# Hybrid decoder layer on eight cores: the first main tile's attention and output run beside the sample's recurrence and attention

## The edit

The sample gets places in SBUF of its own (`mixT_s`, `pT_s`, `yn_s`, `hc_s`, `st_s`, its rotary scratch) and PSUM banks 0 to 3; `M0` uses banks 4 to 7 for its projections, attention and output. The places in the prologue are renumbered: projections of `M0` at k = 8 to 15, the sample's recurrence at 16 to 27, the attention of `M0` at 20 to 31, the sample's attention at 35 to 46, the norm, output projection, residual and layer norm of `M0` at 24 to 47, and the sample's norm and output at 47 to 57, after which the next tile's projection follows at once. The sample's elementwise operations are done on the four channel groups together instead of one by one. The order of GpSimd's loads changes: the q, k and v columns of `w_in` and the rotary table come ahead of the sample's input and the gate columns, the next tile's inputs (`xT_load`) ahead of all but two of the eight `gu_cast`, and the second norm's vectors go last. The diff, cut to its core (left out are the same renamings of banks and buffers elsewhere, and the waits that go with them):

```diff
 
-Q_STATE, Q_XR, Q_XE, Q_CONV, Q_XB, Q_GATE, Q_ACTS, Q_NEG, Q_ROOT, Q_REC, Q_Y = 8, 10, 11, (12, 12, 13, 13), 14, 15, 16, 17, 18, 19, 20
-Q_MIXL, Q_SSQ, Q_CO, Q_LO = 22, 23, 24, 25
+Q_M0 = 8
 Q_TAIL = 16
-Q_QKV = 22
-Q_KT = 26
-Q_ATT = 28
+Q_STATE, Q_XR, Q_XE, Q_CONV, Q_XB, Q_GATE, Q_ACTS, Q_NEG, Q_ROOT, Q_REC, Q_Y = 16, 17, 18, (19, 19, 20, 20), 21, 22, 23, 24, 25, 26, 27
+Q_M0ATT = 20
+Q_M0MIX, Q_M0ADD, Q_M0SUM, Q_M0YN, Q_M0MT = 24, 26, 31, 32, 33
+Q_M0OUT = (36, 39, 42, 45)
+Q_QKV = 28
+Q_MIXL, Q_SSQ, Q_CO, Q_LO = 28, 29, 30, 31
+Q_KT = 33
+Q_ATT = 35
 Q_DIV = Q_ATT + 11
-Q_RMS, Q_YN, Q_MT, Q_OUT = 42, 43, 44, 46
-Q_M0MIX, Q_M0ADD, Q_M0SUM, Q_M0VAR = 48, 49, 50, 51
-Q_LN_ROOT, Q_LN_ADD, Q_HB, Q_HT = 50, 51, 52, 53
-Q_M0 = 26
-Q_M0ATT = 42
-NSIDE = 55
+Q_RMS, Q_YN, Q_MT, Q_OUT = 47, 48, 49, 51
+Q_LN_ROOT, Q_LN_ADD, Q_HB, Q_HT = 53, 54, 55, 56
+NSIDE = 58
 ATT_AT = 22
...
 
-    kcb = hidT[:, 13:17, :].rearrange("p a b -> p (a b)").rearrange("p (b c) -> p b c", c=128)
+    kcb = hs_sb[:, :, :].rearrange("p a b -> p (a b)").rearrange("p (b c) -> p b c", c=128)
     vaugc = hidT[:, 17:22, :].rearrange("p a b -> p (a b)")[:, 0:(NB + 1) * 130].rearrange("p (b j d) -> p b j d", j=2, d=65)
-    qT_s = mixT[:, 0:4, 64:64 + NS]
-    kT_s = mixT[:, 4, 64:64 + NS]
+    qT_s = wdn_f[:, 1856:1984].bitcast(BF16).rearrange("p (c q) -> p c q", q=NS)
+    kT_s = wdn_f[:, 1984:2016].bitcast(BF16)
+    mixT_s = hidT[:, 16, :].rearrange("p (k n) -> p k n", n=NS)
+    pT_s = gg_sb[:, :, :].rearrange("p a b -> p (a b)").bitcast(BF16).rearrange("p (r x) -> p r x", r=4)
+    rot_smp = h1T[:, 0:5, :].rearrange("p a b -> p (a b)").bitcast(F32)
+    yn_s = h1T[:, 0, :]
+    hc_s = h1T[:, 1:3, :].rearrange("p a b -> p (a b)")
+    st_s = h1T[:, 5, 0:64].bitcast(F32)
+    rstd_s = h1T[:, 5, 64:96].bitcast(F32)
+    bnst_s = h1T[:, 5, 96:120].bitcast(F32).rearrange("p (a b) -> p a b", b=6)
+    xe_flat = xe_sb[:, :, :].rearrange("p a b -> p (a b)")
+    smp_xc = wdn_f[:, 0:448].rearrange("p (c n) -> p c n", n=112)[:, :, 48:112]
+    smp_x0, smp_y0, smp_y1 = (wdn_f[:, o:o + 256].rearrange("p (c n) -> p c n", n=NS) for o in (448, 704, 960))
+    smp_xb = wdn_f[:, 1216:1344].bitcast(BF16).rearrange("p (c n) -> p c n", n=NS)
+    smp_g = gg_sb[:, 0, 0:256].rearrange("p (c n) -> p c n", n=NS)
     kTc = xh[:, 1, 1, :].bitcast(BF16)
...
     def xr_ps(T, c):
-        return ps[4][:, 64 * c:64 * c + 64] if T == SMP else ps[bank_xr(T, c)][:, :]
+        return ps[0][:, 64 * c:64 * c + 64] if T == SMP else ps[bank_xr(T, c)][:, :]
 
     def gt_ps(T, c):
-        return ps[5][:, 64 * c:64 * c + 64] if T == SMP else ps[bank_gt(T, c)][:, :]
+        return ps[1][:, 64 * c:64 * c + 64] if T == SMP else ps[bank_gt(T, c)][:, :]
 
     def r_ps(T, c):
-        return ps[6][:, 64 * c:64 * c + 64] if T == SMP else ps[6 if is_pfx(T) else 4 if T > M0 else 2][:, :]
+        return ps[2][:, 64 * c:64 * c + 64] if T == SMP else ps[6 if is_pfx(T) else 4 if T > M0 else 2][:, :]
 
     def i_ps(T, c):
-        return ps[7][:, 64 * c:64 * c + 64] if T == SMP else ps[7 if is_pfx(T) else 5 if T > M0 else 3][:, :]
+        return ps[3][:, 64 * c:64 * c + 64] if T == SMP else ps[7 if is_pfx(T) else 5 if T > M0 else 3][:, :]
 
     def ssq_ps(T):
-        return ps[5][0:NS, 0:8] if T == SMP else ps[2 if T == M0 else 4][:, 0:8]
+        return ps[1][0:NS, 0:8] if T == SMP else ps[4][:, 0:8]
 
     def bank_q(T, s):
-        return 4 if T == SMP else 2 * (s % 2) if T == M0 else 4 + 2 * (s % 2)
+        return 0 if T == SMP else 4 + 2 * (s % 2)
 
     def bank_kv(T, s):
-        return 5 if T == T0 or is_pfx(T) else 6 if T == SMP else 1 + 2 * (s % 2) if T == M0 else 5 + 2 * (s % 2)
+        return 5 if T == T0 or is_pfx(T) else 2 if T == SMP else 5 + 2 * (s % 2)
 
     def bank_qkt(T, s):
         if is_pfx(T):
             return 0
         if T > M0:
             return s if s < 2 else s + 2
-        return 2 * (s % 2) if T == M0 else 4 if T == SMP else 5
+        return 4 + 2 * (s % 2) if T == M0 else 0 if T == SMP else 5
 
...
             for s in range(4):
-                if k == Q_M0 + 4 * s:
-                    if s < 2:
-                        pe.wait_ge(*l_a[M0, 2 * s + 1, "GE"])
-                    else:
+                if k == Q_M0 + 2 * s:
+                    if s == 0:
+                        pe.wait_ge(*c_wq.all())
+                    if s >= 2:
                         pe.wait_ge(*q_a[M0, s - 2, "KTC"])
                         pe.wait_ge(*q_v[M0, s - 2, "BV"])
                     qkv_proj(M0, s, True)
-                if k == Q_M0 + 4 * s + 2:
+            for s in range(4):
+                if k == Q_M0 + 2 * s + 2:
                     qk_transposes(M0, s, True)
+            for s in range(4):
+                if k == Q_M0MT:
+                    mix_transposes(M0, s)
+                if k == Q_M0OUT[s]:
+                    out_rows(M0, s)
             i = k - Q_M0ATT
...
                 pe.wait_ge(*(l_a[M0, 2, "XE"], l_v[M0, 3, "C3"], l_a[M0, 3, "TR"], l_a[M0, 3, "TI"])[c])
+                if c == 0:
+                    pe.wait_ge(*c_wg.all())
                 proj_fm(M0, c, 512 + c * 128, gt_ps(M0, c), "GT")
             for k in range(4 * NU, NSIDE):
                 side(k)
-            for s in range(4):
-                mix_transposes(M0, s)
 
...
 
+        def out_rows(n, s):
+            _, nsub, nt = n_of(n)
+            if s == 0:
+                if n <= M0:
+                    pe.wait_ge(*c_wout.all())
+                pe.wait_ge(*l_a[n, 3, "MIX"])
+            pe.wait_ge(*a_a[n, nsub - 1 if s == 0 else s, "MTC"])
+            for dh in range(2):
+                if s >= 2:
+                    pe.wait_ge(*o_v[n, s - 2, dh, "H"])
+                bank = ps[bank_out(n, 2 * s + dh)]
+                for c in range(8):
+                    m = pe.matmul(bank[0:nt, :], mix_of(n, c, s * nt, nt), w_out_sb[:, c, dh * 512:(dh + 1) * 512],
+                                  start=c == 0, stop=c == 7)
+                m.then_inc(*o_p.tick(n, s, dh, "Y"))
+
         def out_proj(n):
-            _, nsub, nt = n_of(n)
-            if n == SMP:
-                pe.wait_ge(*c_wout.all())
-            pe.wait_ge(*l_a[n, 3, "MIX"])
-            for s in range(nsub):
-                pe.wait_ge(*a_a[n, nsub - 1 if s == 0 else s, "MTC"])
-                for dh in range(2):
-                    if s >= 2:
-                        pe.wait_ge(*o_v[n, s - 2, dh, "H"])
-                    bank = ps[bank_out(n, 2 * s + dh)]
-                    for c in range(8):
-                        m = pe.matmul(bank[0:nt, :], mixT[:, c, s * nt:(s + 1) * nt], w_out_sb[:, c, dh * 512:(dh + 1) * 512],
-                                      start=c == 0, stop=c == 7)
-                    m.then_inc(*o_p.tick(n, s, dh, "Y"))
+            for s in range(n_of(n)[1]):
+                out_rows(n, s)
 
...
         front()
-        out_proj(M0)
         proj(M0 + 1, M0)
...
                 ve.wait_ge(*q_v[PX + T, 3, "ROT"])
+            if T == T0:
+                ve.wait_ge(*q_v[M0, 3, "ROT"])
+                ve.wait_ge(*q_p[M0, 3, "QKT"])
+            if T == M0 and s:
+                ve.wait_ge(*q_v[M0, s - 1, "ROT"])
             if q:
...
                     sq_add(M0, c)
-            if k == Q_M0VAR:
+            if k == Q_M0SUM:
                 rstd_in(M0)
+                norm_var(M0)
+            if k == Q_M0YN:
+                norms(M0)
+            for s in range(4):
+                if k == Q_M0OUT[s] + 1:
+                    h_evac(M0, s)
+                    ln_stats(M0, s, 1)
+                    ln_mul(M0, s, 1, OFF_L1G)
+                if k == Q_RMS:
+                    ln_add(M0, s, 1, OFF_L1B)
             if k == Q_LN_ADD:
                 ln_add(T, 0, 1, OFF_L1B)
             for s in range(4):
-                if k == Q_M0 + 4 * s + 1:
+                if k == Q_M0 + 2 * s + 1:
                     qkv(M0, s, s + 1, True)
...
         def smp_step(t):
-            for c in range(4):
-                sl = slot_of(SMP, c)
-                prev = hcar_s[:, c, :] if t == 0 else sl.y1[:, (t - 1) * 16:t * 16]
-                tm = sl.x0[:, t * 16:(t + 1) * 16]
-                if t == 0:
-                    ve.wait_ge(*l_a[SMP, c, "EA"])
-                    ve.wait_ge(*l_v[SMP, c, "U2"])
-                else:
-                    ve.wait_ge(*s_v[c, t - 1, "HA"])
-                ve.tensor_tensor(tm, sl.y0[:, t * 16:(t + 1) * 16], prev, ALU.mult).then_inc(*s_v.tick(c, t, "HM"))
-            for c in range(4):
-                sl = slot_of(SMP, c)
-                ve.wait_ge(*s_v[c, t, "HM"])
-                cur = sl.y1[:, t * 16:(t + 1) * 16]
-                ve.tensor_tensor(cur, cur, sl.x0[:, t * 16:(t + 1) * 16], ALU.add).then_inc(
-                    *(s_v.tick(c, t, "HA") if t < 3 else l_v.tick(SMP, c, "SC")))
+            prev = hcar_s if t == 0 else smp_y1[:, :, (t - 1) * 16:t * 16]
```

(136 more changed lines are left out.)

111 lines of the change are left out of this document (57 added, 54 removed).

## The computation

```python
def decoder_layer(x, positions, conv_hist, lru_h0, k_buf, v_buf, ...):
    z = jnp.einsum('bsd,de->bse', x, w_in) + b_in
    xr, gate, q, k, v = jnp.split(z, SPLITS, axis=-1)          # 512, 512, 512, 128, 128 columns
    x_ext = jnp.concatenate([conv_hist.astype(xr.dtype), xr], axis=1)
    xc = causal_conv(x_ext, conv_w, conv_b)                    # width 4
    lru_out, lru_last = rg_lru(xc, lru_h0, w_a, b_a, w_x, b_x, lru_lambda)   # h = a*h + u along time
    y_lru = jax.nn.gelu(gate) * lru_out
    q = rope(q.reshape(bsz, seq, N_HEADS, HEAD_DIM), positions)
    k = rope(k.reshape(bsz, seq, N_KV_HEADS, HEAD_DIM), positions)
    if k_buf is None:
        y_attn = swa_banded(q, k, v, sinks)                    # window 128, sinks
    else:
        y_attn, new_k, new_v = swa_with_buffer(q, k, v, k_buf, v_buf, sinks, positions)
    mixed = jnp.concatenate([rms_norm(y_lru, g_lru), rms_norm(y_attn, g_attn)], axis=-1)
    y_mix = jnp.einsum('bse,ed->bsd', mixed, w_out) + b_out
    h1 = layer_norm(ALPHA * x + y_mix, ln1_g, ln1_b)
    hid = jax.nn.silu(jnp.einsum('bsd,df->bsf', h1, w_gate)) * jnp.einsum('bsd,df->bsf', h1, w_up)
    ffn = jnp.einsum('bsf,fd->bsd', hid, w_down)
    h2 = layer_norm(ALPHA * h1 + ffn, ln2_g, ln2_b)
    return h2, new_conv, lru_last, new_k, new_v
```

## Where the time went without the edit

| | us |
|---|---|
| Median of 3 runs, slowest core | 1692.19 (1691.25 to 1693.72) |
| The profiled execution | 1695.05 |
| Span of its slowest core, from first to last instruction | 1693.5 |
| TensorE matmul busy in the span | 1507.1 (89%) |
| VectorE busy | 1177.8 (70%) |
| ScalarE busy | 852.3 (50%) |

### Profiler output for the unedited kernel

The page is one execution under the profiler, slowest core; times in us unless marked ns, Lnnn a source line. Parts: engine busy times, 40 slices in busy tenths (PEclk is TensorE's granted clock), DMA queues, the critical chain, the costliest instruction groups (busy, mean ns, idle before and its releaser), DMA issues.

```text
span 1693.5 us, 27374 instructions; the slowest of 8 cores (1678.8 to 1693.5 us)
## 1 busy us (share of the span) xinstructions
PE 1507.1 (89%) x8233; PEld 705.7 (42%) x8233; DVE 1177.8 (70%) x2281; ACT 852.3 (50%) x1454; POOL 74.3 (4%) x86
## 2 busy tenths in 40 slices
PE   4556678989999999999999999899999999979995
PEld 1223334434543454444543454345444444334532
DVE  2786755666886688768796788768876889673316
ACT  3844345851685257643675168525763466523100
POOL 4021000000000000000000000000000000000000
PEclk9777789999999999999999999999999999988998
DMA  9999994576167625855267615761475437623655
GB/s 149 198 116 130 140 118 116 158 201 134 36 191 219 147 49 154 234 159 94 87 196 204 129 39 179 225 147 28 144 226 160 87 100 209 188 70 100 181 162 181
DMA packets 99143, 245.04 MB, mean 145 GB/s; under 512 B 16340, under 2 KB 35924, under 8 KB 98264
## 3 DMA queue, kind: packets, MB, share of 16 engines
q1 hardware_dynamic: 65720, 182.22, 34.7%
q0 software_dynamic: 33280, 61.07, 25.7%
HBM read 252.47 MB, written 37.10 MB: 171 GB/s over the span
## 4 chain that ended last, share of the span: by engine, by line
PE 64%; DMA 12%; DVE 9%; issue 7%; ACT 6%; another core or an unknown queue 1%; DVEq 1%; SPq 1%; POOL 0%; ACTq 0%; POOLq 0%
PE ps L726 14%; PE ps L741 13%; PE ps L433 10%; PE ps L764 9%; DMA wgu<-wgu_b 5%; DMA hidT<-xpreT 5%; PE ps L479 3%; PE ps L807 3%; PE ps L483 2%; PE ps L789 2%; DMA wdn<-wdn_b 1%; DMA w_in_sb<-w_in 1%; DVE xh L1258 1%; ACT pg_sb L1079 1%; DVE pg_sb L1663 1%
## 5 line engine op out<-in xcount | busy, mean ns | idle before, releaser
L726 PE MATMUL ps<-h1T,wgu 128*128 128x512 bf16 x1408 | 340.6, 382 | 18.8 <-DMA wgu<-wgu_b 16.4
L741 PE MATMUL ps<-h1T,wgu 128*128 128x512 bf16 x1408 | 338.3, 380 | 9.9 <-DVE hidT L1629 9.9
L764 PE MATMUL ps<-wdn,hidT 128*128 128x512 bf16 x1232 | 282.9, 379 | 7.1 <-DVE hidT L1629 4.3
L1629 DVE TENSOR_TENSOR hidT<-hs_sb,ps 128x512 bf16<-128x512 f32 x176 | 120.5, 685 | 143.6 <-PE ps L741 104.2
L726 PEld LDWEIGHTS ps<-h1T,wgu 128*128 128x128 bf16 x1408 | 137.1, 98 | 184.9 <-issue 29.7
L741 PEld LDWEIGHTS ps<-h1T,wgu 128*128 128x128 bf16 x1408 | 137.3, 98 | 177.2 <-issue 17.4
L433 PE MATMUL ps<-hidT,w_in_sb 128*128 128x512 bf16 x736 | 167.3, 386 | 15.7 <-DMA hidT<-xmainT 10.9
L1258 DVE SCALAR_TENSOR_TENSOR xh<-xh,st,vrow_sb 128x1024 f32<-128x1024 f32 (+1 forms) x132 | 168.2, 1283 | 8.1 <-DVE st L1615 0.9
L764 PEld LDWEIGHTS ps<-wdn,hidT 128*128 128x128 bf16 x1232 | 114.2, 98 | 142.9 <-issue 21.9
L1125 ACT ACTIVATE hs_sb<-ps 128x512 f32<-128x512 f32 x176 | 105.0, 597 | 123.8 <-PE ps L728 62.7
L807 PE MATMUL ps<-w_out_sb,mix_sb 128*128 128x512 bf16 (+1 forms) x528 | 118.5, 386 | 0.8 <-ACT mix_sb L1089 0.8
(11 more groups left out here) (278 smaller groups left out, 2083.0 us busy)
## 6 DMA issues: line engine op xcount, KB each, us to landing
wgu<-wgu_b SPq DMA_DIRECT2D x176, 512.0 KB, 4.2
wdn<-wdn_b SPq DMA_DIRECT2D x198, 256.0 KB, 3.4
xh<-xmain POOLq DMA_DIRECT2D x32, 512.0 KB, 7.0
yp<-xh SPq DMA_DIRECT2D x32, 512.0 KB, 5.8
xh<-vrow_sb SPq DMA_DIRECT2D x28, 512.0 KB, 6.6
wgu_b<-w_gu POOLq DMA_DIRECT2D x6, 1536.0 KB, 106.8
hidT<-xmainT POOLq DMA_DIRECT2D x8, 1024.0 KB, 24.0
hidT<-xpreT POOLq DMA_DIRECT2D x7, 1024.0 KB, 19.8
```

Of the source, the lines that this page charges most:

```text
L726: m = pe.matmul(bG[:, :], wgu[:, sl, 0, k, :], h1T[:, k, :], start=k == 0, stop=k == 7)
L741: m = pe.matmul(bU[:, :], wgu[:, sl, 1, k, :], h1T[:, k, :], start=k == 0, stop=k == 7)
L764: m = pe.matmul(ps[s][:, :], hidT[:, f, s * 128:(s + 1) * 128], wdn[:, i % 4, f2, :], start=f == 0, stop=f == NF - 1)
L1629: ve.tensor_tensor(hidT[:, f, :], sg[:, f % 2, :], ps[(2 * f + 1) % 4][:, :], ALU.mult).then_inc(*f_v.tick(T, f, "HD"))
```

## Timing with the edit

New time over old: 1.0092, so slower.

The changed kernel took 1706.91 us (median; 1704.95 to 1712.68) against 1692.19 us. The ratio is 1.0092, 95% interval 1.0076 to 1.0108: slower by about 15 us, where 20 us faster was forecast.

The account below looks back on a forecast made before the run. Bound by the engines' order and the transfers. At most 60 us out, 25 back: 35 us head start, less 15 for stalled weight loads, about 20 us faster; 1672 us, 1657 to 1687 with 8 chances in 10.

Parts of the forecast that it names:

- The head start of 35 us: First gate matmuls of the feed-forward: start some 35 us earlier, at about 226 instead of 261.4 us.
- the 33 us between the starts of the two attentions: Prologue: most of this stretch, from the sample's attention at 127.4 to M0's exponentials at 160.9 us, can be taken out.
- the 16 us of output projection: Prologue: M0's output projection, put beside the sample's attention, takes its 16.0 us out of the old chain.
- 25 us: Prologue: estimated take-back by VectorE's work, only packed closer, and the sample's norm, output and transposes, alone at the end.
- The sample's tail: End of prologue: sample's norm, output and transposes, formerly beside M0's attention, stand alone; with VectorE's work they cost 25 us.
- The wait for the next tile's input: TensorE's 10.9 us wait goes, because the next tile's inputs are loaded ahead of most weight casts.
- The casts last until about 265: DMA queues: no bytes disappear, so the weight casts still fill the queues until about 265 us.
- 15 us for their effect: Feed-forward's start amid casts: its next two or three load groups each wait about 15.9 us, against one before; some 15 us.
- The way to the other side: Weight reads starved by casts, VectorE's queue and sample's tail eat the head start: 1700 us; slower by over 0.2%, chance 0.08.

## Review

### Why the prediction was wrong

The changed kernel took 1706.9 us, 0.92% more than the kernel before. The main cause of the loss: the change moves the end of the sample's work, on the slowest cores, from about 190 us to about 223 us, and SyncE issues behind it, in order, the store of the sample's hidden state and the first three weight loads of the feed-forward. Issued at 224 us they need about 50 us (the store 48.0 us, the weights 51.8), because the DMA engines are full of weight casts until about 265 to 270. M0's copies into the feed-forward's input wait for the store, which reads a strip that they overwrite, and TensorE idles 23.8 us in the projections of the next tile. With the store given a place of its own the changed kernel was 0.61% slower than the kernel before, and with the weights issued first as well 0.13%. The kernel before with nothing changed but that the sample's two stores and these loads are issued only from about 221 us on was 0.75% slower than without that (1706.9 us), nearly the whole loss of the changed one. With the casts of the down weights held back until the store had landed, the store took 1.9 us instead of 48.0: the backlog makes it slow.

**The head start of 35 us: wrong, and it was the step that failed first.** The prediction took the 33 us between the starts of the two attentions and the 16 us of output projection as time that packing takes out, and let 25 us come back. In truth the next tile's projections start later: 225.7 us against 211.2, medians of the cores. The casts of the down weights, a third of the bytes of all casts, were then left out of both kernels, so that the changed kernel's store and weights land within a few us. It still took 1693.3 us and the kernel before 1672.7, 1.1% apart, with the first gate matmul of the feed-forward (the gate, below) 18.8 us later. On the slowest cores the stretches compare so:

- Before: sample's recurrence 93 to 127 us, sample's attention beside M0's projections 127 to 158, M0's attention beside the sample's output 158 to 190. Together 97 us, with VectorE busy for 73 of them.
- After: M0's attention beside the sample's recurrence 103 to 144, norms and cache keys to 157, sample's attention beside M0's output to 194. From 93 that is 101 us, with VectorE busy for 67.

Two long stages and a short one replaced three, and each long one is longer than what it replaced (41 us against 34 or 32, 37 against 31): as the traces read, two chains of short operations in one order of issue wait on one another in turn. The waits of TensorE from 93 to 157 us in the changed kernel (total, times, longest) show it standing in M0's attention for VectorE's divisions (first row) and ScalarE's exponentials (third), and in the sample's gates for ScalarE's cast (second):

```profile
PE ps L718 <- DVE st L1597: 13.1, 2, 6.9
PE ps L590 <- ACT wdn L1047: 7.5, 1, 7.5
PE ps L706 <- ACT pg_sb L1130: 5.2, 4, 2.6
```

That the order of issue causes the lengthening was read from the traces and not tried by a run of its own, and the comparison with fewer casts holds the whole change, the order of GpSimd's loads included. Some microseconds go with another part of the change. GpSimd's five additions for the first tile's residual ran as three and, some 50 us later, two in the kernel before. In the changed kernel they come closer together, and on some cores as one block of 11.5 us. With fewer casts this was so on four cores, and those began the projections at 231.4 to 235.2 us, the other four at 225.4 to 229.6. One VectorE operation of the sample's convolution stood as long as the block on the slowest of them. Even the four cores without the block, at 227.3 us (median), are 14 us behind the 212.9 us of the kernel before with fewer casts.

**The sample's tail: its kind was right, its size too small.** The sample's norm, output and transposes, now alone at the end, were put into one 25 us together with VectorE's denser work. From the end of the sample's attention to the start of the projections the changed kernel needs 29 us (193.4 to 222.7), in which TensorE is busy for 10.7; it waits 11.1 us for VectorE, which finishes M0's last layer norm and four additions of 1.3 us first, and 6.9 us for the sample's own layer norm. In the kernel before this tail ran beside M0's attention, and the 23 us between the attention and the projections (190 to 213.4) had 18.3 us of TensorE work, M0's output projection for the most part.

**The wait for the next tile's input: right in kind.** Loading it ahead of most casts removed the wait. The forecast gain of 10.9 us was that of the slowest core; the others waited 8.1 us at most. Where neither the store nor the first weights were waited for, the gate came 36.5 us after the start of the projections instead of 44.2, medians of the cores, a gain of 7.7 us. It did not help, since the projections started 14.5 us later.

**The casts last until about 265: right; 15 us for their effect: wrong in place.** The prediction charged it to the weight groups loaded after the feed-forward's start, as in the kernel before, and had no term for the store. It did not ask what else SyncE issues, behind what, and what waits for it. The store had 11 us of slack (landed 233.7, wanted 244.9) and lost it when it was issued 33 us later. The first three weight groups had next to none: issued at 190 us they land at about 264 (median of the three on the slowest core), and while the slowest core did not wait for them, five others did, 2.3 to 11.0 us. By the time the changed kernel's gate started, the casts were over and no early group was waited for, where every core of the kernel before waited 2.3 to 14.8 us for weights soon after its gate. So 29 us at the gate (284.7 against 255.4) became 15 us at the first down matmul (367.9 against 352.7) and in the total.

**The way to the other side, named at 1700 us,** was close to what happened: a crowded VectorE, the sample's tail, and weights that stay out until the casts are through. It did not name the store, which held TensorE up. It was given 8 chances in 100, and the head start had been worked out from when stages start in the old trace rather than from the length of the chain that each new stage would hold.

### What to carry to other kernels

Overlapping two chains of short dependent operations need not shorten their sum (101 us here, where it was 97): compare the new chain's end, stage by stage, and look at what is now last and alone. When a stage moves later, list every transfer that its engine's queue issues behind it and who waits for each; this store of 128 KB cost nothing while there were 11 us of slack behind it, and up to 23.8 us of TensorE's time once its source was about to be overwritten. While a bulk conversion of weights fills the DMA engines, holding it back for the sake of a small transfer can move the bytes to where they are waited for: with the down casts held back until the store had landed, the changed kernel was still 0.79% slower than the kernel before. Read a mark on all cores before building on it: the slowest core did not have waits for weights that five others had.

### What the runs showed of the hardware

- A 128 KB store took 48.0 us beside the casts and 1.9 us on free engines, a 512 KB weight load 51.8 against 6.0 us (medians of three). Both stood on SyncE's queue, the casts on GpSimd's. The Trainium skill, "DMA: Bandwidth & Descriptors", section "Queues, rings and completion order", says that each DMA engine takes turns between the queues packet by packet. The traces agree to this extent: in the kernel before the store landed at 233.7 us, with the DMA share still 0.87 at 240 to 260, so a small transfer passes the backlog, but slowly.
- Issued earlier is not landed earlier. With the first three weight loads of the changed kernel issued at 157 us, their median time to landing was 120.5 us, to about 278; issued at 224 us they took 51.8 us, to about 276; issued at 190 us in the kernel before, 73.2 us, to about 264 (slowest core of each run). The first of the three did land in time when issued at 157: the gate started at 265.0 us, instead of 277.4 with the same kernel's loads issued at 226 to 235 us.
- A transfer can be slower for others issued behind it on the same queue. With the four down casts left out of the kernel before, which GpSimd issues after the inputs of M0 + 1, the second of these inputs landed in 52.1 us instead of 61.9 (medians of the cores; 46.5 to 58.0 against 57.8 to 64.1). For the first, 40.8 against 43.3, the cores' ranges overlap.
- A VectorE operation on 128x64 elements lasted 6.97 us in the changed kernel (its like last 0.3) at 105.4 us, while GpSimd ran three additions for 6.93 us from 105.38:

```profile
105.39 6.97 DVE L1331 TENSOR_SCALAR wdn<-wdn,bfm_sb 128x64 f32<-128x64 f32 x1
```

  It stood in the sample's convolution, and TensorE's 7.5 us wait in front of the sample's gates, in the middle of M0's attention, follows it. The Trainium skill, "SBUF — State Buffer", section "Who interferes with whom", has the two engines share a pair of ports under an exclusive lock, which fits this row. In the kernel before the same three additions stretched three rotary operations to 6.8 us in all. In the changed kernel with fewer casts GpSimd's five additions ran as one block of 11.52 us on the slowest core, the same VectorE operation lasted until its end, and TensorE's wait grew to 12.0 us:

```profile
109.90 11.56 DVE L1331 TENSOR_SCALAR wdn<-wdn,bfm_sb 128x64 f32<-128x64 f32 x1
```
